# A block's scaling and turning one slot later in layer 0 of a two-layer streaming encoder

**Trace summary.** One profiled execution on the slowest core, in us unless ns is written; L12 is line 12 of the kernel. 1 busy time (PEld: TensorE's weight loads), 2 busy tenths in 40 slices (PEclk: granted clock), 3 DMA queues, 4 the chain that ended last, 5 costly groups with the idle time before them and its releaser, 6 DMA issues.

```text
span 2016.6 us, 43134 instructions; the slowest of 8 cores (2002.3 to 2016.6 us)
## 1 busy us (share of the span) xinstructions
PE 1854.7 (92%) x14888; PEld 948.9 (47%) x14888; DVE 828.0 (41%) x1912; ACT 774.3 (38%) x1085; POOL 679.2 (34%) x1257
## 2 busy tenths in 40 slices
PE   4799998998698999999999999989789999999997
PEld 2455555555343444444444455545334444444443
DVE  4666776657464121111124435556463111211134
ACT  5456655565453212121133326666543111121232
POOL 6645554545123423332243011011024223233332
PEclk9999999999799999999999999999799999999999
DMA  9756666664836214224054454454442403122012
GB/s 248 124 96 113 118 115 117 119 115 91 135 77 126 58 27 84 42 42 84 1 109 69 83 117 82 78 104 98 126 106 54 84 1 63 22 43 42 1 74 104
DMA packets 215154, 171.00 MB, mean 85 GB/s; under 512 B 155584, under 2 KB 197728, under 8 KB 210272
## 3 DMA queue, kind: packets, MB, share of 16 engines
q0 software_dynamic: 12192, 82.19, 21.7%
q1 hardware_dynamic: 200304, 77.15, 18.3%
q10 hardware_dynamic: 2448, 8.91, 1.4%
HBM read 176.42 MB, written 38.30 MB: 106 GB/s over the span
## 4 chain that ended last, share of the span: by engine, by line
PE 76%; DMA 8%; DVE 5%; issue 5%; POOL 3%; ACT 1%; SPq 1%; DVEq 0%; POOLq 0%; ACTq 0%
PE ps L1398 23%; PE pf L1380 12%; PE po L1380 12%; PE po L1314 5%; PE pf L1240 4%; DMA akv<-kv 3%; PE pf L1443 3%; PE pf L1447 3%; PE pf L1454 3%; PE ps L1277 2%; DMA B<-on 2%; PE ps L1491 2%; PE po L1525 2%; PE pf L1248 2%; PE pf L1422 1%
## 5 line engine op out<-in xcount | busy, mean ns | idle before, releaser
L995 DVE TENSOR_TENSOR h<-ps,h 128x1024 f32<-128x1024 f32 x136 | 166.6, 1225 | 731.9 <-PE ps L1398 731.9
L1143 ACT ACTIVATE pt<-ps 128x1024 bf16<-128x1024 f32 (+2 forms) x312 | 299.6, 964 | 224.6 <-PE ps L1277 165.5
L1162 ACT ACTIVATE rl<-po 128x512 f32<-128x512 f32 (+1 forms) x160 | 84.8, 532 | 490.4 <-PE po L1380 484.3
L1240 PE MATMUL pf<-wqkv,A 128*128 128x384 bf16 x1088 | 229.0, 330 | 8.2 <-DVE kv L893 5.2
L744 POOL TENSOR_TENSOR h1a<-rl 128x512 bf16<-128x512 f32 (+1 forms) x160 | 147.9, 927 | 255.0 <-ACT rl L1162 253.3
L744 POOL TENSOR_TENSOR h1b<-rl 128x512 bf16<-128x512 f32 (+1 forms) x160 | 145.1, 912 | 254.7 <-ACT rl L1162 253.8
L1314 PE MATMUL po<-vx,pt 128*128 128x129 bf16 x2176 | 176.6, 223 | 37.3 <-DVE oc L903 36.7
L1209 ACT ACTIVATE pt<-ps 128x768 bf16<-128x768 f32 (+2 forms) x184 | 154.2, 866 | 96.6 <-DVE ps L1028 49.3
L1314 PEld LDWEIGHTS po<-vx,pt 128*128 128x128 bf16 x2176 | 127.2, 99 | 90.0 <-issue 85.0
L1162 ACT ACTIVATE rl<-pf 128x512 f32<-128x512 f32 (+1 forms) x160 | 85.3, 533 | 153.6 <-PE pf L1380 138.5
L1099 ACT ACTIVATE jk<-h 128x1024 bf16<-128x1024 f32 x68 | 71.8, 1056 | 154.2 <-DVE h L995 92.9
(11 more groups left out here) (141 smaller groups left out, 2514.1 us busy)
## 6 DMA issues: line engine op xcount, KB each, us to landing
akv<-kv SPq DMA_DIRECT2D x136, 128.0 KB, 3.4
y<-ys SPq DMA_DIRECT2D x17, 512.0 KB, 2.6
cv<-cavx POOLq DMA_DIRECT2D x8, 1040.0 KB, 16.7
ck<-cakt POOLq DMA_DIRECT2D x8, 1024.0 KB, 11.0
w1b<-w_ff POOLq DMA_DIRECT2D x4, 2048.0 KB, 12.6
w2b<-w_ff POOLq DMA_DIRECT2D x4, 2048.0 KB, 12.7
h<-x ACTq DMA_DIRECT2D x13, 512.0 KB, 15.1
wqkv<-w_a_qkv POOLq DMA_DIRECT2D x16, 384.0 KB, 8.5
```

The source lines that it names most:

```text
L995: e.tensor_tensor(h[:, t, :], PS[k % 2][:].rearrange("p a n -> p (a n)"), h[:, t, :], ALU.add).then_inc(*hadd_done[l].up())
L1143: e.activation(out=PT[g % 3][:, :, 0:n], in_=PS[g % 2][:, :, 0:n], func=AF.Exp, scale=0.125).then_inc(*exp_done.up())
L1162: e.activation(out=RL[fc % 2][:, 0:n], in_=ring4(k)[:, 0:n], func=AF.Relu).then_inc(*relu_done[l].up())
L1240: ins = e.matmul(PF[:, q % 2, 0:384], A[:, kc, t * 128:(t + 1) * 128], W[u % 2][:, kc, :], start=(kc == 0), stop=(kc == 7))
```

**Timings so far.**

| | us |
|---|---|
| three runs: lowest, median, highest | 2018.26, 2022.24, 2127.83 |
| profiled execution: its own time | 2018.72 |
| profiled execution: span of the slowest core (of 2002.3 to 2016.6) | 2016.6 |
| PE busy in the span | 1854.7 (92%) |
| DVE busy in the span | 828.0 (41%) |
| ACT busy in the span | 774.3 (38%) |
| POOL busy in the span | 679.2 (34%) |

**Computes.**

```python
# layer 0; 8 heads, two score maps per head
q, k, v = split(rmsnorm(h, g_attn[0]) @ w_a_qkv[0], 3); q, k = rope(q), rope(k)
p = softmax(s[:, :, 0]) - lam * softmax(s[:, :, 1])      # s = q k^T / 8, chunk mask
o = p @ v                                                # per head, 128 wide
o = rmsnorm(o, a_subln[0]) * (1.0 - lam0)
h = h + o.reshape(nb, ns, 1024) @ w_a_o[0]
h = h + square(relu(rmsnorm(h, g_mlp[0]) @ w_ff1[0])) @ w_ff2[0]
```

**Modification.** In the slot loops of VectorE and SyncE the lists of blocks for `block_scale` and `turn_block` are taken from three slots back in place of two. The other stages of a block, GpSimd's among them, keep their slots.

```diff
@@ sync_program, slot loop of layer 0
-                for n in L0["done"][g - 2]:
+                for n in L0["done"][g - 3]:
                     turn_block(n)
```

**After the run.** Slower: a run takes 0.62% more time than it did.

The changed kernel is slower: the ratio of its time to that of the kernel before is 1.0062, with a 95% interval of 1.0041 to 1.0082, which is some 12.5 us on 2022 us. The comparison is of executions in which no die ran at a lower clock than the other: 2027.9 to 2042.6 us now, 2017.4 to 2022.2 us before. The profiled execution took 2042.64 us, with a span of 2039.9 us on the slowest core.

What follows compares the result with a forecast made beforehand. TensorE, busy 92% of the span, was taken to bound the kernel, kept waiting mainly by VectorE. A gain of 12 us less a cost of 1 us took 2022 us to about 2011 us, range 1996 to 2028 us.

Steps and rivals of the forecast that it cites:

- a gain of 12 us: TensorE's 28 waits for the copy out of PO, 36.7 us: 11 to 17 us off, taken as 12 us.
- a cost of 1 us: Later turning at the output projection's wait and the last block's turn: 0 to 2 us added at each, 1 us in sum.
- VectorE's own wait for the power: VectorE before the scaling, waiting 50 times for GpSimd's power, 53.4 us in all: most of it should go.
- the price of the later turning: Output projection's 13.5 us wait and last block's 13.93 us turn: 0 to 2 us more each, or nothing where a load decides.
- an outcome to the other side: Scaling ahead of another block's copy, query and key turns held back, two turned-block waits several us longer: 2032 us; no separate chance.

**Why the prediction was wrong.**

The forecast was 2011 us, 11 us faster, from a gain of 12 us and a cost of 1 us. The kernel became slower, by 0.62% (interval 0.41 to 0.82%), some 12.5 us on 2022 us.

**The gain in TensorE's waits came as forecast, but only half of it would have reached the kernel's time.** The forecast said that taking the scaling out from between GpSimd's power and VectorE's copy out of `PO` would bring 12 us. TensorE's waits for that copy fell from 35.1 to 24.1 us (means over the cores), and the last load of the key and value cache, which TensorE's progress releases, started 9.4 us earlier, at 488.5 instead of 497.9 us. VectorE's own wait for the power, of which "most" was to go, fell by a little over half, from about 54 to 24 us. Where the loss below was avoided, the kernel gained 4.5 to 5.5 us.

**The step that failed is the price of the later turning**, "a slot later may add 0 to 2 us at each place". At the last block's turn nothing was added: TensorE's wait there was 4.1 us before and is 3.6 us now. At the first output projection the wait for a turned block went from 12.2 to 29.9 us on average, and to 53.8 us on the core that set the time of the profiled execution. The forecast treated that wait as a slot's delay. It is a collision of transfers, and the change altered which transfers meet. The forecast also named an outcome to the other side, 2032 us, in which the scaling falls ahead of another block's copy, SyncE holds back the turns of queries and keys behind the later turning, and the waits for turned blocks grow by several us each. It had the right place and sign, but its time is near the measured one by luck. With the scaling alone moved the kernel was slightly faster (0.9978), and with the turning alone moved it was unchanged (1.0005), so neither of these two is the reason.

**The main cause of the loss** is that the two moves together change the order of two of SyncE's transfers against the last cache load, so that the cache load, the turns of queries and keys, and the next weight loads run into one another. In the kernel before, the turn of one block (number 59 of 72) stood ahead of the store of one projection item (130), and that store left 0.05 to 0.07 us ahead of the 2 MB cache load and took 14.6 to 17.4 us to land. Five items later GpSimd stood 2.7 to 5.5 us for the store's buffer, an accidental brake, and so the loads of the output and MLP weights came 16.4 to 19.2 us behind the cache load. In the changed kernel the turn of block 59 stands behind that store, and VectorE is no longer late. The store leaves 0.9 us ahead of the cache load and lands after 3.2 to 4.0 us. Two things come with that. GpSimd is not held, and the weight loads come at 14.8 us on all cores. And on six cores the first half of the cache load takes 12.7 to 17.9 us in place of 7.9 to 10.9, so that the turn of item 133 is still under way when the weight loads come. On these six, single turns of items 133 to 135 then take 12.8 to 29.3 us (the instruction on SyncE), with block turns behind them in SyncE's order, and TensorE idles: its wait is 30.6 to 53.8 us, 18 to 42 us more than the average before. The other two cores had their weight loads as early, but cache loads of 10.3 and 10.9 us; item 133's turn had ended 13.6 and 14.1 us behind the cache load, and the wait was 11.6 and 12.1 us. So the lost brake is not enough by itself.

This was tested from four sides. Each move alone brings no loss (0.9978 and 1.0005); it takes both. With both moved but the weight loads held until the last turns had landed, the loss was gone (0.9997, interval 0.9985 to 1.0010), although the cache load stayed slow on four cores, while the same hold in the kernel before changed nothing (1.0006). So the early weight loads are needed for the loss. With both moved but block 59 alone turned early, the ratio was 0.9973 (0.9953 to 0.9994); with the scaling moved and block 59 alone turned late, it was 1.0103 (1.0035 to 1.0171), with the slow cache load on all eight cores. The place of one SyncE instruction out of 72 of its kind decides between some 5 us gained and some 12 to 21 us lost.

**Why even without the collision the gain is half of the forecast.** The kernel gained 0.22 to 0.27%, 4.5 to 5.5 us, although the cores reached the last cache load 8.5 to 9 us earlier. With block 59 turned early the mean span of the cores was 2003.2 us, against 2010.0 us: 6.8 us. The slowest core, which sets the time, fell by 4.8 us only (2011.8 against 2016.6 us). So some 2 us are lost between the cache load and the end, which was not traced, and 2 us more between the mean and the slowest core.

**What stays open.** Why the cache load lands later when a block's turn is issued between the store and it was not isolated; with the loads held it did so on only four of eight cores. That the slow cache load is needed as well as the early weight loads rests on the two cores above, and whether it would bring a loss with the brake in place was not run. The hold shows that a turn next to the cache load alone takes up to 9.9 us, and the weight loads make it some 28; which of the two loads (`wo`, `w1a`) does it, and why the DMA engines then move so little, stays open.

The Trainium skill, page "DMA: Bandwidth & Descriptors", section "Issuing engines are not separate DMA queues", says that DMAs started by the scalar, sync or gpsimd engine run on the same 16 DMA engines and interleave. The trace agrees: on one core SyncE's instruction that turns item 133 went from 2.11 to 28.46 us when GpSimd's loads met it, and the `wo` load from 10.0 to 33.7 us to landing. The same section calls the time on the sequencer to start a DMA usually small relative to the DMA itself; here the measurement differs, since the 28.46 us are the duration of SyncE's own issuing instruction, and this turn landed 48.8 us after that instruction began.

**What to carry to other kernels.**

Before moving work to a later slot, look at what the late engine was holding back: list the large loads that its progress, or a buffer it frees, releases, and see what is in flight when they start earlier. A wait that ends on a DMA is not priced by the slots that it is moved, but by the transfers that it will meet. Where loads must not meet a burst of transposing DMAs, say so with a wait of their own, on a queue whose engine has nothing urgent behind it (such a queue was not tried); with the hold on GpSimd the loss was gone, but so was the gain (0.9997 against 0.9973 with one block turned early), and on one core GpSimd stood still for 13.1 us and TensorE then waited 8.1 us for `PO` in one piece.

**What the hardware showed that was not expected.**

- A transposing DMA's issuing instruction on SyncE took 1.2 to 3.0 us for the last three items in the kernel before. In the changed kernel one to three of them took 12.8 to 29.3 us on seven of the eight cores, where 2 MB of cache, 1.3 MB of `wo` and 2 MB of `w1a` came one behind the other on GpSimd's queue. All of SyncE's later transfers stood behind it.
- Turns issued before the weight loads were delayed by them too: on one core the turns of items 131 and 132, issued 2.4 and 5.9 us behind the cache load, landed after 39.5 and 46.3 us, against 14.8 and 12.1 us before, and 13.3 to 19.9 and 10.7 to 18.0 us over the cores with the weight loads held.
- The total moved fell while the DMA engines were recorded as busier: 57 GB/s at a share of 1.25, against 138 GB/s at 0.80 in the same 20 us of the kernel before (core 1, 520 to 540 us). Before, the last of these loads had landed at 534.5 us, and now at 541.4 us.
- With one block's turn issued between a 128 KB store and the cache load, and the store so 0.9 us ahead of the load in place of 0.25 us behind it, the time was 0.9 to 1.3% longer (ratios of 1.0062 and 1.0103 against 0.9973).
- In the hole TensorE's granted clock was 0.50 (1.2 GHz) from 520 to 540 us, in which TensorE did nothing (core 1); before, with 8.09 us of matmuls in the same stretch, it was 0.68, a mixture of its two levels (1.2 and 2.4 GHz).
